# Dilated attention: queries stored by residue modulo 16, scores scattered into token order, and a new order of work

**Trace summary.** The page is one execution under the profiler, slowest core; times in us unless marked ns, Lnnn a source line. Parts: engine busy times, 40 slices in busy tenths (PEclk is TensorE's granted clock), DMA queues, the critical chain, the costliest instruction groups (busy, mean ns, idle before and its releaser), DMA issues.

```text
span 5425.0 us, 156268 instructions; the slowest of 8 cores (5381.1 to 5425.0 us)
## 1 busy us (share of the span) xinstructions
PE 4458.4 (82%) x59804; PEld 2529.1 (47%) x59804; DVE 3809.5 (70%) x5061; ACT 3922.8 (72%) x4785; POOL 1236.1 (23%) x1670
## 2 busy tenths in 40 slices
PE   5787788799988777888888888878878788898887
PEld 2333344434446444555555555445445445554443
DVE  3333778863359767888888898978778788875222
ACT  3465767687768788888888776667688787886553
POOL 3322211222220001221111221333222222222222
PEclk8899899999989898999999999999998899999998
DMA  8645332233334463555565566787733455468997
GB/s 209 199 133 161 108 112 90 98 131 113 107 110 130 141 165 104 141 129 141 144 154 127 144 171 192 212 248 221 230 104 99 121 148 125 128 177 236 281 266 214
DMA packets 852808, 849.36 MB, mean 157 GB/s; under 512 B 315792, under 2 KB 758384, under 8 KB 840304
## 3 DMA queue, kind: packets, MB, share of 16 engines
q1 hardware_dynamic: 755888, 540.80, 38.7%
q0 software_dynamic: 96192, 298.57, 16.1%
HBM read 625.31 MB, written 213.79 MB: 155 GB/s over the span
## 4 chain that ended last, share of the span: by engine, by line
PE 35%; DVE 22%; issue 15%; DMA 14%; ACT 11%; SPq 2%; POOL 1%; DVEq 1%; ACTq 0%; POOLq 0%
DVE s_lane L1067 8%; PE pair L754 6%; PE pair L767 6%; PE pair L798 5%; DVE s_lane L1065 5%; ACT s_areaR L944 3%; ACT s_rbuf L930 3%; DMA s_areaM<-Mask 3%; DMA Bres<-s_areaR 3%; PE pair L813 2%; PE pair L876 2%; DVE s_score L1043 2%; PE pair L846 2%; ACT s_lane L939 2%; PE pair L829 2%
## 5 line engine op out<-in xcount | busy, mean ns | idle before, releaser
L944 ACT ACTIVATE s_areaR<-pair 128x1024 bf16<-128x1024 f32 x1056 | 1057.6, 1023 | 436.6 <-PE pair L818 396.0
L939 ACT ACTIVATE s_lane<-s_score,s_cand 128x1664 fp8e5<-128x1664 f32 (+6 forms) x496 | 1031.7, 2081 | 135.2 <-DVE s_cand L1100 123.2
L1065 DVE TENSOR_SCALAR s_lane<-s_score,s_cand 128x4096 uint8<-128x4096 f32 (+10 forms) x682 | 982.9, 1441 | 47.1 <-DVE s_cand L1100 1.9
L1067 DVE TENSOR_SCALAR s_lane<-s_score,s_cand 128x3968 uint8<-128x3968 f32 (+10 forms) x682 | 936.0, 1372 | 0.0
L798 PE MATMUL pair<-s_lane,s_ident 128*128 128x64 f16 x24924 | 894.4, 198 | 8.9 <-DVE s_lane L1067 4.4
L798 PEld LDWEIGHTS pair<-s_lane,s_ident 128*128 128x128 bf16 x24924 | 840.3, 101 | 23.2 <-issue 17.7
L813 PE MATMUL pair<-s_ident,s_areaM 128*128 128x512 bf16 x2100 | 676.2, 395 | 109.1 <-ACT s_rbuf L930 47.2
L1043 DVE SCALAR_TENSOR_TENSOR s_score<-s_rbuf,s_wi_all,s_score 128x1024 f32<-128x1024 f32 (+7 forms) x624 | 689.3, 1110 | 87.1 <-ACT s_rbuf L930 68.9
L1223 POOL DMA_DIRECT2D Bres<-s_areaR x384 | 389.2, 1014 | 1520.8 <-DVE s_areaR L1136 827.0
L930 ACT ACTIVATE s_rbuf<-pair 128x1024 f32<-128x1024 f32 (+7 forms) x624 | 538.4, 888 | 222.4 <-PE pair L786 193.0
L754 PE MATMUL pair<-s_areaR 128*128 128x512 bf16 x2048 | 498.3, 394 | 70.0 <-DVE s_areaR L1011 31.5
(11 more groups left out here) (120 smaller groups left out, 6090.4 us busy)
## 6 DMA issues: line engine op xcount, KB each, us to landing
s_areaR<-Va SPq DMA_DIRECT2D x308, 260.0 KB, 4.0
s_areaR<-KaT SPq DMA_DIRECT2D x307, 256.0 KB, 4.3
s_areaM<-Va SPq DMA_DIRECT2D x204, 260.0 KB, 4.1
s_areaM<-KaT SPq DMA_DIRECT2D x203, 256.0 KB, 4.4
Bres<-s_areaR POOLq DMA_DIRECT2D x384, 130.0 KB, 3.9
s_areaR<-Bres POOLq DMA_DIRECT2D x192, 260.0 KB, 5.4
s_areaM<-x SPq DMA_DIRECT2D x64, 512.0 KB, 6.1
s_areaR<-x POOLq DMA_DIRECT2D x64, 512.0 KB, 7.4
```

Of the source, the lines that this page charges most:

```text
L939: e.activation(out=lane[x % 2][:, at:at + w].bitcast(FP8), in_=score[x % 2][:, c0:c0 + w], func=ACTF.Sign, bias=cand[x % 2][:, k:k + 1].bi ...
L944: e.activation(out=pbuf[n % 2], in_=lg[plan.slot("lg", ("aq", n))][:], func=ACTF.Exp, scale=0.125).then_inc(sem["ae"], 1)
L1065: i = e.tensor_scalar(out=o, in0=score[x % 2][:, c0:c0 + w], scalar1=T, scalar2=None, op0=ALU.is_ge)
L1067: i = e.tensor_scalar(out=o, in0=score[x % 2][:, c0:c0 + w], scalar1=T, scalar2=60.0, op0=ALU.is_ge, op1=ALU.add)
```

**Starting point.**

| | us |
|---|---|
| median of 3 runs | 5380.8 (5372.63 to 5391.58) |
| profiled execution: span of the slowest core | 5425.0 (the 8 cores: 5381.1 to 5425.0) |
| PE busy | 4458.4 (82%) |
| PE weight loads | 2529.1 (47%) |
| VectorE busy | 3809.5 (70%) |
| ScalarE busy | 3922.8 (72%) |
| GpSimd busy | 1236.1 (23%) |
| chain that ended last, shares | PE 35%, VectorE 22%, issue 15%, DMA 14%, ScalarE 11% |

**Computes.**

```python
# A) sparse: an indexer scores all causal keys, each query keeps its top 256, which are attended (8 heads)
# B) dilated window attention (8 heads), three patterns merged by their softmax denominators
DIL_PATTERNS = ((128, 1), (512, 4), (2048, 16))
def dilated_pattern(q, k, v, window, dilation, bias_table):
    # query t sees t - j*dilation, j = 0..window/dilation
    qs, ks, vs = to_segments(q), to_segments(k), to_segments(v)     # one residue class modulo dilation each
    # blocks of 128 queries of one class against the same and the previous block of 128 keys
    logits = jnp.einsum('bqhd,bkhd->bhqk', qq, kk) * scale + bias
    logits = jnp.where(mask, logits, -jnp.inf)
    pexp = jnp.exp(logits - m[..., None]); den = jnp.sum(pexp, axis=-1)
    num = jnp.einsum('bhqk,bkhd->bqhd', pexp, vv)
x = x + concat(a_out * silu(za), b_out * silu(zb)) @ w_out
```

**Patch.**

1. The queries of the dilated mixer are written within each block of 512 tokens by residue modulo 16 (token m * 16 + r at place r * 32 + m). The vector operation that normalises them writes that order.
2. The score matmuls of a unit take their queries from this layout by views, and write their columns into PSUM in token order by a view with a stride of 16, 4 or 1 elements (dilation 1, 4, 16).
3. A key block that two query blocks use (the current block of the first, the previous of the second) is loaded once and multiplies 256 columns. A unit has 6 score matmuls for 8, and 4 where the unit is the first of its class, where the masked region before the sequence is no longer multiplied.
4. The planner: `LATE` has about 70 kinds for 25, most with one value for each quarter of the plan (`PHASE`, 1300 us each); planned costs are set anew; a wake time for each engine and a charge for a change of matmul shape are added; `SLOW` is gone. All engines' orders come out anew. What an item does is otherwise as it was.

```diff
 PACE = 0.809
-LATE = {"ci": 0.22, "be": -0.38, "ss": 0.43, "cd": -0.11, "aq": 0.03, "up": 0.14, "fc": 0.45, "cm": -0.81, "ca": 0.48, "sk": -0.19, "f1": 0.35, "ft": 0.02, "fp": -0.03, "kl": 0.5, "tr": 0.24, "rt": -0.68, "bl": -0.38, "sq": 1.25, "fa": -0.28, "to": -1.13, "gd": -0.31, "vl": 0.25, "ql": -0.14, "fl": -0.77, "jq": 0.04}
-SLOW = 1.08
+PHASE = 1300.0
...
+PEC = 1.05
+DLAT = 1.2
+WAKE = {"pe": 0.31, "act": 0.24, "dve": 0.21, "pool": 0.1, "sp": 0.1}
+SWITCH = 0.1
+HALF = {"sk": (1, 1), "aq": (0, 1), "bq": (0, 1)}
...
+    def late(self, kind, at):
+        v = LATE.get(kind, 0.0)
+        return v[min(3, int(at / PHASE))] if isinstance(v, tuple) else v
...
-                at = max(at, self.end[self.back[take, n]])
+                at = max(at, self.end[self.back[take, n]] + WAKE[eng])
...
+        if eng == "pe":
+            first, final = HALF.get(key[0], (0, 0))
+            cost += SWITCH if first != self.mode else 0.0
+            self.mode = final
...
-                at += LATE.get(h[2][0], 0.0)
+                at += self.late(h[2][0], at)
...
-            yield it("pe", SLOW * {1: 0.87, 4: 1.1, 16: 1.45}[units[n % NU][1]], ("bq", n), [("bl", n // NU), ("vl", n)] + pace, "lg")
+            yield it("pe", {1: 0.75, 4: 0.80, 16: 0.95}[units[n % NU][1]], ("bq", n), [("bl", n // NU), ("vl", n)] + pace, "lg")
...
+        def queries(t, dil, r, c, n):
+
+            if dil == 1:
+                return t.rearrange("p (g r u j) -> p g u r j", r=16, u=4, j=8)[:, c // 4, c % 4:c % 4 + n]
+            if dil == 4:
+                return t.rearrange("p (g z r j) -> p g r z j", r=4, z=4, j=32)[:, c:c + n, r]
+            return t.rearrange("p (a g r j) -> p a g r j", g=4, r=16, j=32)[:, c:c + n, :, r, :]
+
+        def scores_in_order(t, dil):
+
+            if dil == 1:
+                return t.rearrange("p a (j r) -> p a r j", r=16)
+            if dil == 4:
+                return t.rearrange("p a (j z) -> p a z j", z=4)
+            return t.rearrange("p a (g j) -> p a g j", g=4)
...
-                    for u in range(2):
-                        qs = rows(dil, r, c + u, 128)
-                        for o_ in range(2):
-                            ks = rows(dil, r, max(c + u - o_, 0), 128)
-                            for hh in range(2):
-                                col = hh * 512 + u * 256 + o_ * 128
-                                t = e.matmul(o[:, col:col + 128], lhsT=Kb[64 * hh:64 * hh + 64, ks], rhs=Qb[64 * hh:64 * hh + 64, qs], start=False, stop=True, skip_group_check=True)
+                    for kc in range(max(c - 1, 0), c + 2):
+                        q0, nq = max(kc, c), 2 if kc == c else 1
+                        first = {c - 1: 1, c: 0, c + 1: 2}[kc]
+                        for hh in range(2):
+                            hs = slice(64 * hh, 64 * hh + 64)
+                            ov = o[:, hh * 512:(hh + 1) * 512].rearrange("p (a x) -> p a x", a=4)[:, first:first + 3 * nq - 2:3, :]
+                            t = e.matmul(scores_in_order(ov, dil), lhsT=Kb[hs, rows(dil, r, kc, 128)], rhs=queries(Qb[hs, :], dil, r, q0, nq), start=False, stop=True, skip_group_check=True)
...
-                    if gc is not None:
+                    if f[3] == "Qb":
+                        i = e.scalar_tensor_tensor(out=fst[n % 2].rearrange("p (r m) -> p m r", r=16), in0=o.rearrange("p (m r) -> p m r", r=16), scalar=qkg[:, gc:gc + 1],
+                                                   in1=rsb[n % 2].rearrange("p (m r) -> p m r", r=16), op0=ALU.mult, op1=ALU.mult)
+                    elif gc is not None:
                         i = e.scalar_tensor_tensor(out=fst[n % 2], in0=o, scalar=qkg[:, gc:gc + 1], in1=rsb[n % 2], op0=ALU.mult, op1=ALU.mult)
```

The planned costs of the other items change likewise, for example:

```diff
-            yield it("act", 0.905, ("be", n), [("bq", n)] + ([("bp", n - 2)] if n > 1 else []), None, ("lg", ("bq", n)))
+            yield it("act", 0.915, ("be", n), [("bq", n)] + ([("bp", n - 2)] if n > 1 else []), None, ("lg", ("bq", n)))
...
-            yield it("pool", 1.05, ("fs", t), [("fa", t)], lat=4.0)
+            yield it("pool", 1.05, ("fs", t), [("fa", t)], lat=6.5)
```

More of the change, by code:

```diff
@@ L67, in __init__ @@
         self.sizes = sizes
+        self.mode = 0
         self.turn = Counter()
@@ L77, in when @@
                 return None
-            at = max(at, self.end[k])
+            at = max(at, self.end[k] + WAKE[eng])
         if take:
@@ L83, in when @@
                     return None
-                at = max(at, self.end[self.back[take, n]])
+                at = max(at, self.end[self.back[take, n]] + WAKE[eng])
         return at
     def put(self, item, at):
-        eng, cost, key, _, take, give = item[:6]
+        eng, cost, key, _, take, give, lat = item
+        if eng == "pe":
+            first, final = HALF.get(key[0], (0, 0))
+            cost += SWITCH if first != self.mode else 0.0
+            self.mode = final
         self.free[eng] = at + cost
-        self.end[key] = at + cost + (item[6] if len(item) > 6 else 0.17)
+        self.end[key] = at + cost + lat
         self.order[eng].append(key)
@@ L114, in run @@
             at, n = best
-            self.put(live[n][1], at - LATE.get(live[n][1][2][0], 0.0))
+            self.put(live[n][1], self.when(live[n][1]))
             h = next(live[n][0], None)
@@ L132, in it @@
     if lat is None:
-        lat = {"pe": 0.2, "sp": 2.5, "pool": 0.2}.get(eng, 0.12)
-    return (eng, cost, key, tuple(after), take, give, lat)
+        lat = {"sp": 3.0, "pool": 0.05}.get(eng, 0.0)
+    if eng == "pe":
+        cost = cost * PEC
+    return (eng, cost, key, tuple(after), take, give, DLAT * lat)
 FMA = [(4, 128 * j, 128, "qi", 128 * j, None) for j in range(2)] + [(4, 256, 64, "ki", 0, None)]
@@ L217, in prep @@
             s = k // 4
[L218 to L224, removed]
+            yield it("sp", 0.45, ("xl", k), [("xn", k - 2)] if k > 1 else [], lat=6.0)
+            yield it("act", 1.036, ("sq", k), [("xl", k), ("k1",)] + ([("tr", k - 2)] if k > 1 else []))
+            yield it("act", 0.21, ("lx", k), [("sq", k)])
+            yield it("act", 0.092, ("ex", k), [("lx", k)])
+            yield it("dve", 0.66, ("xn", k), [("ex", k)])
+            yield it("pe", 0.455, ("tr", k), [("xn", k), ("cl0",)] + (tokens_done(s - 2) + [("xt", s - 2)] if s > 1 else []), "lA")
+            yield it("act", 0.915, ("cx", k), [("tr", k)] + (tokens_done(s - 2) + [("xt", s - 2)] if s > 1 else []), None, ("lA", ("tr", k)))
             if k % 4 == 3:
@@ L242, in fwork @@
             gc = f[5]
-            yield it("pe", SLOW * 1.78, ("jm", n), ready(s) + weight_in(s, f[0]), "pf")
+            yield it("pe", 1.76, ("jm", n), ready(s) + weight_in(s, f[0]), "pf")
             old = [("js", n - 2)] if n > 1 else []
             if gc is not None:
[L246 to L250, removed]
+                yield it("act", 0.486, ("jq", n), [("jm", n)] + ([("jb", n - 2)] if n > 1 and jm[n - 2][2][5] is not None else []))
+                yield it("pe", 0.216, ("jb", n), [("jq", n)], "pS")
+                yield it("act", 0.578, ("jl", n), [("jb", n)] + ([("jo", n - 2)] if n > 1 else []), None, ("pS", ("jb", n)))
+                yield it("act", 0.518, ("je", n), [("jl", n)])
+                yield it("dve", 0.657, ("jo", n), [("je", n)] + old, None, ("pf", ("jm", n)))
             else:
-                yield it("dve", 0.62, ("jo", n), [("jm", n)] + old, None, ("pf", ("jm", n)))
+                yield it("dve", 0.596, ("jo", n), [("jm", n)] + old, None, ("pf", ("jm", n)))
             yield it("pool", 1.05, ("js", n), [("jo", n)], lat=2.5)
@@ L258, in twork @@
             old = [("ts", n - 2)] if n > 1 else []
[L259 removed]
+            yield it("pe", 1.76, ("tm", n), ready(s, tt) + weight_in(s, f[0]), "pt")
             if f[1] == "v":
@@ L262, in twork @@
             else:
-                yield it("act", 0.49, ("t1", n), [("tm", n)] + ([("to", n - 2)] if n > 1 else []))
-                yield it("act", 0.49, ("t2", n), [("t1", n)])
-                yield it("act", 0.49, ("t3", n), [("t2", n)])
+                yield it("act", 0.486, ("t1", n), [("tm", n)] + ([("to", n - 2)] if n > 1 else []))
+                yield it("act", 0.609, ("t2", n), [("t1", n)])
+                yield it("act", 0.518, ("t3", n), [("t2", n)])
                 yield it("dve", 0.62, ("to", n), [("t3", n)] + old, None, ("pt", ("tm", n)))
@@ L331, in score_pe @@
             wid = min(1024, 128 * (blocks[n][2] + 1) - k0)
-            yield it("pe", SLOW * (0.1 + 0.00022 * wid), ("sk", m), [("ql", n), ("ci", n), ("kil", blocks[n][1])] + ([("ss", m - 2)] if m > 1 else []) + (over_banks if blocks[n][0] >= XP else []), "lA" if blocks[n][0] < XP else "lg")
+            yield it("pe", max(0.13, 0.117 + 0.000208 * wid), ("sk", m), [("ql", n), ("ci", n), ("kil", blocks[n][1])] + ([("ss", m - 2)] if m > 1 else []) + (over_banks if blocks[n][0] >= XP else []), "lA" if blocks[n][0] < XP else "lg")
     def score_act():
@@ L336, in score_act @@
```

(32 more changed lines are left out.)

25 lines of the change are left out of this document (13 added, 12 removed).

**Forecast.** No engine alone was taken as the bound where dilated units run beside top-k, scoring and sparse attention; the chain of waits goes through VectorE's comparisons. 5381 - 55 (matmuls) - 85 (orders) = 5240 us, range 5110 to 5370.

**Outcome.** The edit saved 3.6% of the run time.

| | before | after |
|---|---|---|
| median | 5386.19 us (4 runs) | 5187.23 us (4 runs) |
| ratio | | 0.9636, 95% interval 0.9591 to 0.9681 |
| span of the profiled core | 5425.0 | 5176.9 |
| PE busy | 4458.4 | 4300.5 |
| PE weight loads | 2529.1 | 2407.1 |

Each median holds one longer execution (5512.5 and 5267.1 us, the second at a granted clock of 0.91 to 0.93 for about 0.95); the ratios leave such executions out, and other comparisons rest on cores whose granted clock stayed at 0.93 or above, unless the text says otherwise.

A forecast was written before the change was run, and what follows sets the result against it.

The forecast's parts named there:

- The new orders recover about 85 us: Whole kernel: new costs and corrections recover part of PE's 967 us idle and VectorE's waits, 85 us, the least certain term.
- The cheaper matmuls save 114 us of TensorE: Score matmuls of the dilated units, 128 per dilation: queries stored by residue and fewer loads save about 114 of TensorE's 4458 us.
- Half of it lies on the path, 55 us: Dilated units beside top-k and sparse attention: the chain runs mostly beside these matmuls, so half of 114 us counts, about 55.
- The store costs at most 1.5 us an operation, on an engine with idle time: 64 VectorE operations of 0.75 us get scattered output: even at 1.5 us that is 48 us, engine idle 30% of the span.
- Net of the matmul part: Score matmuls with the scattered query store: about 55 us gained, the store's 48 us on VectorE not subtracted in the sum.
- The strongest way to be slower: New order mistimes transfer waits and head-of-line blocks engines while scattered PSUM writes eat the saving: about 5430 us; slower 0.09.
- The sum: Whole kernel: 5381 less 55 for the matmuls and 85 for the orders gives 5240 us.

**Why the forecast of 5240 us held, and which of its steps did not.**

**The main cause.** The new orders do 93 of the 434 top-k rounds (each a step of the search for the rows' thresholds: comparisons on VectorE and ScalarE, a folding sum on TensorE) beside the projections, where 41 were done before, and do so in a projection stage hardly longer: 1660 us for 1604 on core 0. VectorE was busy only 902 us of those 1604. The attention stage behind it then has 244 us less of VectorE's work and 184 us less of TensorE's (69 of these by the cheaper score matmuls), and is 308 us shorter. With the new orders alone, and the old matmuls and store, the kernel took 5163.5 and 5179.8 us against 5372 to 5419 before. With the same planner told to place only 41 rounds early, the ratio went back to 0.998.

**Early rounds are needed, but not enough.** A kernel with the same 93 early rounds but the 25 old corrections (the shifts by kind of item that the planner adds to a start) took 5410 us, no less than the kernel before: by its trace the projection stage was about 155 us longer than in the changed kernel (at a granted clock of 0.92 for 0.96) and the attention stage about 75 us longer (at 0.94 to 0.95). So the gain needs two things together, rounds moved into idle time, and corrections that fit them in without stretching the stages. With 72 early rounds the attention stage fell in step (3794, 3642, 3495 us for 41, 72 and 93), but the time only to 0.989. How much of that is the smaller number and how much a projection stage upset by the added condition was not separated, and the same doubt holds for the run with 41; nor is it known which of the corrections matter.

**The new orders recover about 85 us.** Right in sign, mis-sized. This was called the least certain term and was based on PE's idle time and VectorE's waits for projections and folds. Measured with the orders alone it is about 215 us (0.960 of 5386), within the noise of two executions the whole result. The wait of 190 us for the projection matmul was indeed the place: it is 27 us now. The wait of 141 us for the fold was not: it is 121 us. What the step missed is that time filled there is not worth only itself: it takes work out of a stage three engines share at 75% to 84%. A better size could be had ahead of any run, from the planner itself: its simulation ends at 5093 us for the order before and at 4915 us for the new one, 178 us less; for the plans with 41 and 72 early rounds it ends at 5124 and 5007 us, and with the old corrections at 5114. These ends put the plans in the order of the measured times, apart from the three that measured within 0.3% of each other, though the planned costs of the order before are not those of the others.

**The cheaper matmuls save 114 us of TensorE.** Mis-sized: 68 us, 283.9 to 215.7. The step took the excess over 0.40 us for the strided operands' and estimated 0.45, 0.42 and 0.38 us for dilation 16, 4 and 1. Dilation 16 came out better, 0.38 us for 1.16. The other two did not: 0.61 us in units with six matmuls. The forecast named the scattered PSUM write as a possible cost and put no number to it; it is the whole error. With the same reads and plain writes the six matmuls took 0.39 to 0.40 us, and the line 160 us in all, 125 less than before. The Trainium skill says in "SBUF — State Buffer", section "Door 1: The DMA port swizzle", that any non-contiguous PSUM access pattern slows matmuls down significantly. The trace agrees, 0.61 for 0.40 us at steps of 4 and 16 floats.

**Half of it lies on the path, 55 us.** Not settled, and not refuted. The forecast set the chain of waits of 2500 to 2600 us, with 2.2% in these matmuls, beside busy times of another stretch, 4400 to 4800 us, so it was thinly based. With the orders equal, the attention stage was 66 us longer with the old matmuls and store than in the changed kernel, at a granted clock of 0.93 for 0.95 (medians of the eight cores, 3554 for 3488 us). But it was 42 us longer too in the kernel whose only difference is a store with plain output, where the matmuls are the new ones; that leaves between 24 and 66 us to them. And where the scattered writes to PSUM were left out, 56 us less of TensorE made the stage only 14 us shorter. Whatever it is, it did not show in the time, because of the next point.

**The store costs at most 1.5 us an operation, on an engine with idle time.** Wrong twice. The bf16 output at steps of 32 elements makes it 2.47 us, for 0.75 us plain: 110 us of VectorE. And it was on the path: the projection matmul waits for the PSUM bank that this operation reads, 67.5 us in all. With the permutation moved to the reads the operation took 1.08 us, that wait fell to 11.0 us, and attention began at 1611 us for 1660. What the whole kernel gains by it is not clear of noise: the ratio was 0.955 for 0.964, with intervals that overlap, as 42 of the 64 us gained in the projection stage were lost in the attention stage, for a cause that no run shows. The Trainium skill says in the same section of "SBUF — State Buffer" that consecutive accesses within one 16-byte line of SBUF run at full bandwidth and that crossing to a new line each time is penalised. The trace agrees that there is a penalty: both forms step 64 bytes on one side, and it is 1.7 us with the bf16 write and 0.3 us with the reads (of which one input lies in PSUM).

**Net of the matmul part.** The forecast had 55 us gained. The two halves cancel: the orders alone are as fast as the whole change, within the noise, and the matmul part on the old orders made the kernel slower, 5440 us on the one die with a clock of 0.946 against 5358. There the projection stage grew by 72 us on a core whose clock was the same as before, and the attention stage shrank by 20 to 60.

**The strongest way to be slower,** a newly planned order that mistimes its waits while scattered writes eat the saving, did not come about as a whole, but both its halves are real: the scattered writes, in PSUM and in the store, did eat the saving, and the new planned costs with the old corrections lost the full 200 us.

**The sum.** 5240 us was forecast and 5187 measured, in the range of 5110 to 5370. It is closer than its terms, and that is luck: the term of the orders was 130 us too small, that of the matmuls about 55 us too large.

**What to carry to other kernels.**

When stages with different limits follow each other, look for work of the later stage that needs nothing of the earlier one and place it in the earlier stage's idle engine; then measure the length of both stages, since a bad fit of the same work can cost all that it gives. If a planner simulates the order, compare its simulated ends before forecasting. Here a permutation cost most where it was written: measure the scattered store and the scattered PSUM write as items of their own before counting on the reads they make cheap. And time the parts of a compound change alone, as a gain in one may hide a loss in the other.

**What the runs showed of the hardware.**

- Eight score matmuls of 128 columns took 0.40 us with queries and keys contiguous, 0.58 us with both at steps of 4 bf16 elements and 1.16 us with both at steps of 16.
- Six score matmuls with 1024 columns in all took 0.61 us with the output at steps of 4 or 16 floats in PSUM, and 0.39 to 0.40 us with plain output; queries read in runs of 8 bf16 elements cost nothing beside that.
- A VectorE operation on two fp32 inputs of 128 x 512, one in PSUM and one in SBUF, took 0.75 us plain, 1.08 us with both inputs read at steps of 16 and 2.47 us with the bf16 output in SBUF written at steps of 32 elements, 64 bytes in either case.
